# Delta rule's rates inside the heads' block, and the inverse carried beside its transpose through the levels

**Profiler page.** How to read it: one execution, slowest core, us unless ns; L and a number is a source line. 1 busy time by engine, 2 the same in 40 slices (tenths; PEclk the granted TensorE clock), 3 DMA queues, 4 the chain that set the end, 5 groups by cost and what they waited for, 6 DMA issues and landing times. The chain is left out here.

```text
span 3500.2 us, 54573 instructions
## 1 busy us (share of the span) xinstructions
PE 3084.3 (88%) x23436; PEld 1647.6 (47%) x23436; DVE 1448.0 (41%) x2992; ACT 998.0 (29%) x1928; POOL 218.6 (6%) x169
## 2 busy tenths in 40 slices
PE   7789889887799999799995998986989999985996
PEld 3456555555655555444442333334454554542432
DVE  3566666776348558500023121114242424332222
ACT  2354444543134554510011000002324242320001
POOL 0222222212000000000000000000000000000000
PEclk9899999998799999889997999997999999997998
DMA  4122222222112221243056999994211021027997
GB/s 180 51 73 72 81 86 68 86 85 66 69 56 77 84 86 54 102 156 120 0 205 263 421 421 421 421 374 163 75 48 72 28 75 49 0 94 306 426 426 307
DMA packets 118063, 546.91 MB, mean 156 GB/s; under 512 B 32208, under 2 KB 35008, under 8 KB 82496
## 3 DMA queue, kind: packets, MB, share of 16 engines
q1 hardware_dynamic: 111776, 524.69, 38.8%
q0 software_dynamic: 3456, 12.58, 1.0%
q10 hardware_dynamic: 2592, 6.16, 0.4%
HBM read 511.74 MB, written 31.65 MB: 155 GB/s over the span
## 5 line engine op out<-in xcount | busy, mean ns | idle before, releaser
L2448 PE MATMUL mh_ps<-mh_w_ahead,xmT 128*128 128x512 f32 x768 | 336.5, 593 | 0.0
L536 PE MATMUL rw_ps<-hT,rw_w 128*128 128x512 f32 (+1 forms) x640 | 265.5, 542 | 10.0 <-PEq L63 5.8
L2448 PEld LDWEIGHTS mh_ps<-mh_w_ahead,xmT 128*128 128x128 f32 x768 | 144.9, 191 | 166.8 <-issue 164.9
L2158 PE MATMUL ex_ps<-ex_ring,ex_xs 128*64 128x512 f32 x752 | 208.0, 625 | 13.4 <-DMA ex_ring<-expert_slabs_in 10.7
L1315 PE MATMUL sg_ps<-hTp,sg_w 128*128 128x512 f32 x384 | 170.7, 598 | 0.0
L536 PEld LDWEIGHTS rw_ps<-hT,rw_w 128*128 128x128 f32 x640 | 112.8, 195 | 89.3 <-issue 78.9
L2432 PE MATMUL mh_ps<-xmT,mh_w_ahead 128*128 128x512 f32 x256 | 124.8, 622 | 14.7 <-PEq L63 8.5
L2158 PEld LDWEIGHTS ex_ps<-ex_ring,ex_xs 128*64 128x64 f32 x752 | 66.0, 144 | 128.1 <-issue 125.0
L3091 PE MATMUL ge_ps<-ge_ring,ge_xs 128*64 128x512 f32 x512 | 115.8, 606 | 2.8 <-DVE ge_xs L3195 2.8
L1843 PE MATMUL se_ps<-se_w,se_mT 128*128 128x512 f32 x256 | 113.6, 602 | 5.1 <-DMA se_w<-w_out_in 5.1
L1315 PEld LDWEIGHTS sg_ps<-hTp,sg_w 128*128 128x128 f32 x384 | 73.9, 193 | 91.2 <-issue 91.1
(11 more groups left out here) (631 smaller groups left out, 5321.1 us busy)
## 6 DMA issues: line engine op xcount, KB each, us to landing
ex_ring<-expert_slabs_in SPq DMA_DIRECT2D x134, 1024.0 KB, 26.6
ge_ring<-expert_slabs_in SPq DMA_DIRECT2D x50, 2048.0 KB, 15.6
ex_first<-expert_slabs_in SPq DMA_DIRECT2D x36, 1024.0 KB, 26.2
mh_w_ahead<-head_slabs_in SPq DMA_DIRECT2D x16, 2048.0 KB, 7.8
rw_mod_w<-mod_w_in SPq DMA_DIRECT2D x64, 384.0 KB, 4.1
rw_mod_w<-ada_in SPq DMA_DIRECT2D x64, 256.0 KB, 3.1
sg_kern<-cum_dram SPq DMA_DIRECT2D x64, 256.0 KB, 3.2
ex_ring<-expert_slabs_in SPq DMA_DIRECT2D x7, 2048.0 KB, 14.2
```

Source lines behind the costliest of these rows:

```text
L536: mm = pe.matmul(where[j, part], w[:, k, P * j:P * j + P], tokens, start=k == 0, stop=k == KC - 1)
L2158: mm = pe.matmul(ps[halves[j], bank, :], src[:, k, halves[j]], home(g + j)[0][:, k, :], start=k == 0, stop=k == KC - 1)
L2448: mm = pe.matmul(ps[:, 4 + t, :], xmT[:, k, P * t:P * t + P], w[:, slot, k, :], start=k == 0, stop=k == KC - 1)
```

**Timings so far.**

| what | value |
|---|---|
| time, median of 3 runs | 3501.77 us (3501.66 to 3503.36) |
| the profiled execution's own time | 3502.08 us |
| its span in the profile | 3500.2 us |
| mean granted TensorE clock | 0.938 of full speed |
| TensorE (PE) busy | 3084.3 us, 88% of the span |
| VectorE (DVE) busy | 1448.0 us, 41% |
| ScalarE (ACT) busy | 998.0 us, 29% |

**Reference program.**

```python
def _hybrid_mixer(xm, w_in, conv_w, a_log, dt_bias, gdn_norm_w, w_out):
    proj = jnp.einsum('bsd,de->bse', xm, w_in)
    rq, rk, rv, rg, gq, gk, gv, gz, ga, gb, gate_a, gate_b = _split_columns(proj, IN_WIDTHS)
    ...
    qkv = jax.nn.silu(_causal_conv(jnp.concatenate([gq, gk, gv], axis=-1), conv_w))
    ...
    beta = jax.nn.sigmoid(gb)
    log_decay = -jnp.exp(a_log) * jax.nn.softplus(ga + dt_bias)
    o_g = _gated_delta_rule_chunked(q_g, k_g, v_g, log_decay, beta)
    ...
    merged = jax.nn.sigmoid(gate_a) * y_ret + jax.nn.sigmoid(gate_b) * y_gdn
    return jnp.einsum('bsd,de->bse', merged, w_out)
```

**Modification.** The stage `gdn_decays` is taken out. Its instructions stand in `mixer_heads`: ScalarE's part ahead of its first activations, VectorE's in `step_rates` and `keep_rates`, TensorE's in `cumulate`, between the two halves of the first head's `channel`. The first weight slab is loaded by `settle`, which is given it as `ahead`; the second slab and the tables are loaded by the heads' block.

In the levels, `xt` is turned once, at level 1. From then on `xx` is kept up to date by a product of its own (`v_product`) and a subtraction on VectorE, for levels 1 to 5. The second half of a level's `channel` stands behind the `z` product and no longer ahead of it.

```diff
-def gdn_decays(nc, cst, lg, dt_bias, a_log, tok, w_ahead, first_slabs, tables):
...
-def mixer_heads(nc, cst, xmT, tok, slabs, taps, decay, rope, norm_w, m, w, blank):
+def mixer_heads(nc, cst, xmT, lg, rows, tok, slabs, taps, decay, rope, norm_w, m, w, blank, tables, carried):
...
             @block.sync
             def _(sp):
+                for dst, src in zip((dt_bias, a_log), rows):
+                    sp.dma_start(dst[:, :], src.broadcast_to([P, HEADS])).then_inc(s.rates_in, 16)
                 sp.dma_start(par[:, :, :], taps.rearrange("h p b n -> p h (b n)")).then_inc(s.par_in, 16)
+                sp.dma_start(w[:, 1, :, :], slabs[1]).then_inc(s.ahead_in, 16)
+                for table, src in tables:
+                    sp.dma_start(table, src).then_inc(s.tables_in, 16)
                 sp.dma_start(dec[:, :], decay[0]).then_inc(s.dec_in, 16)
...
                 def invert(h, level):
                     more = h + 1 < HEADS
-                    for k in range(2):
-                        pe.wait_ge(xt_ready[k], LEVELS_UP * h + level)
-                        for u in range(2):
-                            mm = pe.transpose(ps[:, 2 * k, P * u:P * u + P], xt[:, k, P * u:P * u + P], ident)
-                        mm.then_inc(x_turned[k], 1)
-                    if more:
-                        channel(h + 1, 4 * level - 4, 4 * level - 2)
+                    if level == 1:
+                        for k in range(2):
+                            pe.wait_ge(xt_ready[k], LEVELS_UP * h + level)
+                            for u in range(2):
+                                mm = pe.transpose(ps[:, 2 * k, P * u:P * u + P], xt[:, k, P * u:P * u + P], ident)
+                            mm.then_inc(x_turned[k], 1)
                     for k in range(2):
                         pe.wait_ge(x_ready[k], N * h + level)
                         for u in range(2):
                             mm = pe.matmul(ps[:, 2 * k, P * u:P * u + P], mats[:, 0, 2 * k + u, :], xx[:, k, P * u:P * u + P], start=True, stop=True)
                         mm.then_inc(y_product[k], 1)
                     if more:
-                        channel(h + 1, 4 * level - 2, 4 * level)
+                        channel(h + 1, 4 * level - 4, 4 * level - 2)
+                    if level < N:
+                        for k in range(2):
+                            pe.wait_ge(y_masked[k], N * h + level)
+                            pe.wait_ge(xt_ready[k], LEVELS_UP * h + level)
+                            for u in range(2):
+                                mm = pe.matmul(ps[:, 2 * k, 256 + P * u:256 + P * u + P], xt[:, k, P * u:P * u + P], yy[:, k, P * u:P * u + P], start=True, stop=True)
+                            mm.then_inc(v_product[k], 1)
                     for k in range(2):
                         pe.wait_ge(y_masked[k], N * h + level)
+                        pe.wait_ge(xt_ready[k], LEVELS_UP * h + level)
                         for u in range(2):
                             mm = pe.matmul(ps[:, 2 * k + 1, P * u:P * u + P], yy[:, k, P * u:P * u + P], xt[:, k, P * u:P * u + P], start=True, stop=True)
                         mm.then_inc(z_product[k], 1)
+                    if more:
+                        channel(h + 1, 4 * level - 2, 4 * level)
...
-                channel(0, 0, 4 * KC)
+                def cumulate():
+                    pe.wait_ge(s.rates_scaled, 1)
+                    for n, a in enumerate((0, 7)):
+                        g = tok[:, a, :, :].rearrange("p c h -> p (c h)")
+                        pe.matmul(ps[:, 0, 32 * n:32 * n + 16], cst("tri_f"), g, start=True, stop=True)
+                        mm = pe.matmul(ps[:, 0, 32 * n + 16:32 * n + 32], cst("ones"), g, start=True, stop=True)
+                    mm.then_inc(s.rates_summed, 1)
+
+                pe.wait_ge(carried.first, 16)
+                channel(0, 0, 2 * KC)
+                cumulate()
+                channel(0, 2 * KC, 4 * KC)
+                pe.wait_ge(s.decays, 1)
...
             @block.scalar
...
+                act.activation(tok[:, 5, :, :], lg[:, :, HEADS:2 * HEADS], ACT.Sigmoid).then_inc(s.beta_ready, 1)
+                softplus_scalar(act, s, du, dv, 1)
+                act.wait_ge(s.rates_in, 32)
+                act.activation(a_log[:, :], a_log[:, :], ACT.Exp).then_inc(s.a_exp, 1)
+                act.wait_ge(s.decays, 1)
+                act.activation(tok[:, 2:5, :, :], tok[:, 2:5, :, :], ACT.Exp).then_inc(s.decays_exp, 1)
                 for b in range(4):
                     silu(0, b)
...
-                    for level in range(1, LEVELS_UP):
-                        for k in range(2):
-                            act.wait_ge(x_turned[k], N * h + level)
-                            act.copy(xx[:, k, :], ps[:, 2 * k, 0:2 * P]).then_inc(x_ready[k], 1)
-                        if more and level == 5:
-                            silu(h + 1, 0)
+                    for k in range(2):
+                        act.wait_ge(x_turned[k], h + 1)
+                        act.copy(xx[:, k, :], ps[:, 2 * k, 0:2 * P]).then_inc(x_ready[k], 1)
+                    if more:
+                        silu(h + 1, 0)
...
             @block.vector
...
                         tap(h + 1, (level - 3) // 2, 2 * (level - 3) % 4)
+                    if level < N:
+                        for k in range(2):
+                            dve.wait_ge(v_product[k], (N - 1) * h + level)
+                            dve.wait_ge(x_ready[k], N * h + level)
+                            dve.tensor_tensor(units(xx[:, k, :]), units(xx[:, k, :]), units(ps[:, 2 * k, 256:512]), ALU.subtract).then_inc(x_ready[k], 1)
                     for k in range(2):
                         dve.wait_ge(z_product[k], N * h + level)
...
+                step_rates()
                 dve.wait_ge(s.par_in, 16)
                 for b in range(4):
                     for i in range(4):
                         tap(0, b, i)
+                    if b == 1:
+                        keep_rates()
+                dve.wait_ge(s.tables_in, 16 * len(tables))
+                dve.wait_ge(s.beta_ready, 1)
+                dve.wait_ge(s.decays_exp, 1)
+                link(dve.scalar_tensor_tensor(tok[:, 6, :, :], tok[:, 2, :, :], -1.0, tok[:, 5, :, :], ALU.mult, ALU.mult))
...
+            w = late.enter_context(nc.sbuf_tensor("mh_w_ahead", [P, 2, KC, 512], F32, side="right"))
...
-                   (a["norm_mix"], part(mod2, 0, 1), part(mod2, 0, 0)), (a["ab_slab"], 2 * HEADS), wide(2 * HEADS), xT=xmT, x_keep=x_there, rows_there=rows_there)
+                   (a["norm_mix"], part(mod2, 0, 1), part(mod2, 0, 0)), (a["ab_slab"], 2 * HEADS), wide(2 * HEADS), xT=xmT, ahead=[(w[:, 0, :, :], a["head_slabs"][0], heads_in.first)], x_keep=x_there, rows_there=rows_there)
```

More of the change, by code:

```diff
@@ L2389, in mixer_heads @@
         nothing = sb("mh_nothing", [P, D])
+        dt_bias, a_log = sb("mh_dt_bias", [P, HEADS]), sb("mh_a_log", [P, HEADS])
+        dx, du, dv, dz = (sb(n, [P, CH2, HEADS])[:, :, :] for n in ("mh_dx", "mh_du", "mh_dv", "mh_dz"))
         ps = keep.enter_context(nc.psum_tensor("mh_ps", [P, 8, 512], F32))
-        with stage(nc) as (s, block, _):
+        with stage(nc, carried.all) as (s, block, _):
             both = lambda name: [s.named(f"{name}{k}") for k in range(2)]
             w_in, xt_ready, x_turned, x_ready = both("w_in"), both("xt_ready"), both("x_turned"), both("x_ready")
-            y_product, y_masked, z_product = both("y_product"), both("y_masked"), both("z_product")
+            y_product, y_masked, z_product, v_product = both("y_product"), both("y_masked"), both("z_product"), both("v_product")
             @block.sync
             def _(sp):
+                for dst, src in zip((dt_bias, a_log), rows):
+                    sp.dma_start(dst[:, :], src.broadcast_to([P, HEADS])).then_inc(s.rates_in, 16)
                 sp.dma_start(par[:, :, :], taps.rearrange("h p b n -> p h (b n)")).then_inc(s.par_in, 16)
+                sp.dma_start(w[:, 1, :, :], slabs[1]).then_inc(s.ahead_in, 16)
+                for table, src in tables:
+                    sp.dma_start(table, src).then_inc(s.tables_in, 16)
                 sp.dma_start(dec[:, :], decay[0]).then_inc(s.dec_in, 16)
@@ L2414, in _ @@
                 sp.wait_ge(s.blanked, 16 * (blank.shape[0] // P))
+                sp.wait_ge(s.tables_in, 16 * len(tables))
             @block.gpsimd
@@ L2437, in token @@
                     t, slot = n % 4, (1 + n // 4) % 2
+                    if h == 0 and n == 0:
+                        pe.wait_ge(s.ahead_in, 16)
                     if t == 0 and 4 * h + n // 4:
@@ L2802, in chain, with step_rates, keep_rates @@
                         dve.tensor_copy(og[:, 0, :], ps[:, 3, 0:DV]).then_inc(s.o_kept, 1)
+                def step_rates():
+                    dve.wait_ge(s.rates_in, 32)
+                    link(dve.tensor_tensor(dx, lg[:, :, 0:HEADS], per_unit(dt_bias[:, :], CH2), ALU.add))
```

(30 more changed lines are left out.)

**Forecast.** The prediction took TensorE to set the order around the change. Its terms, 17 us at the block's start, 9.5 in heads 0 to 2 and 2.4 in head 3, sum to about 29 us: 3473 us, range 3467 to 3481 us.

**After the run.** Run time went down by 0.56%.

| | before | changed |
|---|---|---|
| time, median of 4 runs | 3502.57 us (3501.66 to 3505.83) | 3483.05 us (3479.90 to 3487.68) |
| the profiled execution's own time / its span | 3502.08 / 3500.2 us | 3482.14 / 3480.5 us |
| TensorE busy, granted clock | 3084.3 us, 0.938 | 3087.3 us, 0.939 |
| VectorE, ScalarE busy | 1448.0, 998.0 us | 1464.1, 982.9 us |

The ratio is 0.9944, with a 95% interval of 0.9932 to 0.9956: the kernel became 19.5 us faster, by the medians. The prediction was 29 us.

A forecast was written before the change was run, and what follows sets the result against it.

The forecast's parts named there:

- the rates, the weights and the block's end: Start of the heads' block: 18.3 us without a large TensorE product, of which the change would gain about 17 us.
- The levels of heads 0 to 2: Inversion levels of the first three heads, TensorE nearly full: 8 to 11 us gained over three heads, summed as 9.5.
- The first term: Heads 0 to 2: next head's products fill TensorE's 2.97 us wait ahead of the chain; about 2.5 us a head.
- The third set of products: Levels of heads 0 to 2: added inverse products, about 0.9 us, replace transposes with their wait, 0.67 us.
- 1 us won in level 6 and lost again in level 1: Heads 0 to 2: level 6 lacks the added products, saving about 1 us; level 1's uncovered copy loses as much.
- the slow products after that gap may keep their pace: Heads 0 to 2, products behind the wait ahead of the chain: no longer slow, up to 1 us gained.
- Head 3: Last head, nothing fills the waits: a level falls from 3.36 to about 2.85 us, gaining about 2.4 us.
- six VectorE passes of 0.43 us: Levels of head 3: these passes make a level about 2.85 us once transpose, copy and their waits leave.
- The rival: Block's start held by tables and ScalarE's rates, nothing won there, added products cost 0.43 us in 20 levels: 3510 us; slower 0.02.

**Why the direction was right and the size too large.**

**What made the kernel faster.** The main cause is the start of the heads' block. With the rates made beside the first head's products and the first slab of head weights loaded a stage earlier, the stretch from the block's first DMA to the first `token` products (the second kind of a head's projections) fell from 47.30 to 30.48 us: 16.8 of the 24.1 us that the change gains between that DMA and the next stage. With the first slab loaded in the heads' block again, and the rest of the change kept, the stretch was 40.38 us. So, with the stage gone, 9.9 us of the 16.8 hang on the early load, and 6.9 us come without it. That split holds in this order only; an early load with the stage kept was not run. The prediction had said 17 us, by this mechanism.

It counted the 18.3 us ahead of the first product as one piece, "the rates, the weights and the block's end". What came last in it were loads and not the rates. The stage's queue waits for both slabs and all four tables. VectorE's last instruction for the rates ended at 2415.15 us, but the last table, issued at 2406.69 us, landed 13.8 us later, at 2420.5 us, and the heads' block began 0.9 us behind that. The timeline of the kernel before, and as the second line the landing time from the view of that table:

```profile
2406.69 0.46 SPq L2308 DMA_DIRECT2D route_bias<-route_b_in  x1
...
DMA to landing us min/median/max: 13.8/13.8/13.8
...
2414.98 0.17 DVE L2353 SCALAR_TENSOR_TENSOR tok<-tok 128x16 f32<-128x16 f32 x1 [0.36 <-ACT tok L2328]
...
2421.37 0.38 SPq L2399 DMA_DIRECT2D mh_par<-gdn_taps_in  x1
```

That table is first read at 3154.4 us. What moving these loads alone would have gained was not run.

**The levels of heads 0 to 2**, the steps in which the matrices are inverted, were forecast at 8 to 11 us: 2.5 us a head for the products moved into the wait ahead of the chain and a shorter level 6, and up to 1 us a head because the products behind that wait would no longer run at half clock (a granted clock of 0.50). The level stretches gave 0.6, 2.4 and 2.4 us. The first term came out near its size, at 2.35 us where the clock is full, and by the cause named: with transposes in every level and only the products moved, each head took 40.11 us instead of 42.63; with the transpose carried and the products not moved, a head at full clock took 42.60 us. The third set of products is about as dear as the transposes with their wait: a level takes 6.11 us where it took 6.17.

Part of that agreement is luck. The parts that the prediction names, 1.7 us for the moved products and 1 us won in level 6 and lost again in level 1, add up to 1.7 us a head and not to 2.5. In head 1 it takes 3.01 us from the first transpose to level 1's first product `y`, where it took 4.63, since half of a level's head products no longer stand ahead of it. Another 0.6 us come from level 5, which took 6.71 us before and takes 6.11 now: TensorE had waited there for VectorE's passes over the next head's earlier products. With the transpose carried and the products left in place, level 5 still took 6.71 us.

The step that failed is "the slow products after that gap may keep their pace", which the sum counts as about 2 us. Those products did keep their pace, but the half clock did not go, it went elsewhere. Windows of 6 us from the chain's first product in heads 0 to 2, before:

```profile
2589.33:2595.33 6.00, 5.87 (x14) 3.29 (x14) 1.67 (x4) 0.51 (x2) 0.00 (x0) 0.75 0.00 0
2748.89:2754.89 6.00, 5.88 (x14) 3.08 (x14) 1.47 (x4) 0.51 (x2) 0.00 (x0) 0.72 0.00 0
2911.54:2917.54 6.00, 5.74 (x18) 3.37 (x19) 2.18 (x5) 0.98 (x3) 0.00 (x0) 1.00 0.00 0
```

The same in the changed kernel, with the 6 us behind the last wait of head 0's chain as the second line:

```profile
2575.99:2581.99 6.00, 5.74 (x18) 3.37 (x19) 2.18 (x5) 0.98 (x3) 0.00 (x0) 1.00 0.00 0
2592.80:2598.80 6.00, 5.97 (x12) 3.10 (x13) 1.78 (x4) 0.92 (x3) 0.00 (x0) 0.72 0.18 38
2733.39:2739.39 6.00, 5.74 (x18) 3.36 (x19) 2.18 (x5) 0.98 (x3) 0.00 (x0) 1.00 0.01 3
2890.66:2896.66 6.00, 5.74 (x18) 3.36 (x19) 2.18 (x5) 0.98 (x3) 0.00 (x0) 1.00 0.00 0
```

In head 0 the half clock now falls behind the wait of level 1, where TensorE has nothing until the copy is done: 42.02 us at a granted clock of 0.96, against 40.28 us at 1.00 in heads 1 and 2, 1.74 us lost. In the chains it falls behind the last wait of all three heads, where before it fell there in head 1 only: from the chain's start to the next head's first transpose the three changes are +0.2, -3.0 and +1.4 us. From the first `token` weights to head 3's first transpose the clock stood at half for 13.7 us before and for 13.7 us after, in both traces of each kernel. So nothing of the clock was won there. In head 3 the first 6 us of the chain run at half, and its end is 1.15 us longer. All that is not levels comes to -0.2 us.

The wait alone does not decide where the clock falls: heads 1 and 2 have the same wait of 1.98 us in level 1 and stay at 1.00. What does decide it stays open.

The Trainium skill, page "TensorE: Matmul & The Clock Gate", section "What's actually happening", says that TensorE runs throttled by default and that activity releases it, at 1.2 or 2.4 GHz. These traces agree: a record of a head product starts every 0.43 us at a granted clock of 1.00, which is the upper level, and every 0.85 us at 0.50, the lower one. Within the heads the lower one comes behind waits of 2 to 3 us, though not behind each: in the kernel before, the 2.96 us ahead of head 2's chain left the clock at 1.00.

**Head 3** was forecast at 2.4 us and gave 1.7. The level was to be set by six VectorE passes of 0.43 us, at 2.85 us; six such passes make 2.6 us, and the prediction does not say where the rest lies. The level takes 3.02 us and is set by TensorE: three sets of products, 0.97, 0.89 and 0.89 us from start to start of what follows, and 0.26 us of wait for the mask. A count of one engine's passes left out the product that waits for the first of them.

**The carried transpose** thus gained 1.7 us in head 3 and nothing in the others. With transposes in every level and the rest of the change kept, the kernel took 3477.35 us, against 3480.99 us for the changed kernel timed beside it; in their traces the two differ by 1.1 us from the block's first DMA to the next stage.

**Ahead of the block** the first trace of the changed kernel was 4.1 us later than that of the kernel before, nearly all of it code that the change does not touch (`settle`, just ahead, now loads the first slab). In the opening, where the same products ran at a granted clock of 0.66 instead of 1.00, it was 3.0 us; it shrank and grew again further on, with 1.8 us at 95 us. That is not the change's: in second traces both kernels showed 0.83 there, and the block's start moved from 2403.07 to 2405.41 us in the one and from 2407.16 to 2404.72 us in the other, so that the changed kernel came 0.7 us earlier. The prediction's range, 3467 to 3481 us, left no room for it; the measured 3483.05 us lie 2 us above. The block itself took 645.6 and 645.5 us in the two traces of the changed kernel, 24.1 us less than the 669.7 us before; timed a second time, beside another set of runs, the changed kernel took 3480.99 us against 3505.0, 24.0 us less by the medians and 22 us by the ratio of 0.9937.

So of the 29 us forecast, 24.1 came inside the block. The shortfall of 4.8 us is 2.8 us in the levels and chains of heads 0 to 2 (6.7 us for 9.5), 0.7 us in the levels of head 3, 1.15 us at its end and 0.2 us at the start. Of the 2.8 us, 2.3 us are the clock's: it was counted as 2 us won and came to 0.3 us lost. The further 4 to 5 us down to the measured 19.5 us are what the two profiled executions show ahead of the block; the other timed runs left no trace.

**The rival** that I had named, a start held by tables and ScalarE's rates, did not occur: the rates are scaled 7.7 us after the first DMA, and TensorE needs them 16 us after it; the last table lands 13.6 us after it, beside the products.

**What to carry to other kernels.**

When a small stage stands between two large ones, look for what the large one's first product needs, load that earlier, and let the small stage's work run beside those products. Look at what the small stage's end waits for, too: here it was a table that nothing read for another 700 us. Independent work on the bottleneck engine is worth most where that engine waits: here the same two products, put behind a level's last product instead of ahead of it, were worth 2.5 us a head, while replacing the transposes by products was worth 1.7 us in the one head that has nothing to fill its waits, and nothing in the others. Don't book a gain for a clock that stays up until the waits that remain have been looked at too: here the time at half clock in the first three heads was the same with the wait ahead of each chain cut from 2.97 to 1.31 us.

**What the runs showed of the hardware.**

Half-clock stretches came at the same places in both traces of a kernel, within the heads' block, though the block's start had moved by over 2 us: head 0's levels were 42.02 and 42.03 us at 0.96 in the changed kernel, and the three chain stretches 116.93, 120.02, 115.43 and 116.93, 120.01, 115.42 us in the kernel before. A change of order upstream moved them: with the first slab late, the same instructions behind the first token weights took 622.0 us instead of 615.1. Up to head 3's first transpose the time at half clock was 13.7 us in the kernel before and in the changed one, 13.6 us with only the products moved beside the new start, 20.5 us with the new start alone, and 27.3 us both with the late slab and with the transposes carried but the products left in place. In the opening they did move from run to run, 0.66 to 1.00 for the same ten us. What decides the places within the block, and how many there are, was not tried.
